# First norm of a conditioned encoder layer: h made by VectorE and ScalarE, c spread by TensorE

**Trace summary.** The page is one execution under the profiler, slowest core; times in us unless marked ns, Lnnn a source line. Parts: engine busy times, 40 slices in busy tenths (PEclk is TensorE's granted clock), DMA queues, the critical chain, the costliest instruction groups (busy, mean ns, idle before and its releaser), DMA issues.

```text
span 979.2 us, 8798 instructions; the slowest of 8 cores (967.5 to 979.2 us)
## 1 busy us (share of the span) xinstructions
PE 761.1 (78%) x3226; PEld 547.7 (56%) x3226; DVE 776.0 (79%) x847; ACT 469.3 (48%) x538; POOL 72.4 (7%) x51
## 2 busy tenths in 40 slices
PE   5177877888778797887979589788888788777776
PEld 2055655566656597765756455555555555445544
DVE  0898989977677676776889999788888778877886
ACT  4211212672020232332369467666666666666664
POOL 0750001000000027100001200000000000000000
PEclk9579999989999998998889889999999999999999
DMA  9949999999999999999998999999999999999992
GB/s 278 345 149 322 328 334 327 346 339 342 329 345 341 332 334 340 342 337 343 313 294 287 339 339 341 325 345 343 340 335 342 342 336 338 339 341 333 342 330 102
DMA packets 44602, 315.74 MB, mean 322 GB/s; under 512 B 4912, under 2 KB 5184, under 8 KB 6800
## 3 DMA queue, kind: packets, MB, share of 16 engines
q1 hardware_dynamic: 43776, 312.18, 94.8%
q0 software_dynamic: 784, 3.01, 0.9%
HBM read 314.65 MB, written 0.52 MB: 322 GB/s over the span
## 4 chain that ended last, share of the span: by engine, by line
DMA 48%; PE 28%; DVE 16%; ACT 4%; issue 3%; SPq 1%; POOL 1%; DVEq 0%; ACTq 0%; POOLq 0%
DMA raw<-in_w_gu 18%; DMA raw<-in_w_in 17%; DMA raw<-in_w_down 10%; DVE w_lo L877 7%; PE PS L367 4%; DVE raw L884 4%; ACT w_hi L659 3%; PE PS L368 3%; DMA raw<-in_w_ada 2%; PE PS L430 2%; PE PS L383 2%; PE PS L431 2%; PE PS L432 2%; PE PS L392 1%; PE PS L394 1%
## 5 line engine op out<-in xcount | busy, mean ns | idle before, releaser
L659 ACT ACTIVATE w_hi<-raw 128x1024 fp32r<-128x1024 f32 x391 | 395.6, 1051 | 403.0 <-DMA raw<-in_w_in 271.4
L877 DVE TENSOR_TENSOR w_lo<-raw,w_hi 128x1024 fp32r<-128x1024 f32 x391 | 467.8, 1234 | 124.3 <-ACT w_hi L659 122.6
L884 DVE CUSTOM_DVE_ANT_0 raw<-raw,cs 128x2048 f32<-128x2048 f32 x96 | 225.0, 2355 | 23.5 <-DMA raw<-in_w_ada 22.9
L367 PE MATMUL PS<-w_hi,h 128*128 128x512 f32 x352 | 158.0, 449 | 57.1 <-DVE w_lo L877 56.4
L368 PE MATMUL PS<-w_lo,h 128*128 128x512 f32 x352 | 141.6, 402 | 0.0
L367 PEld LDWEIGHTS PS<-w_hi,h 128*128 128x128 f32 x352 | 67.5, 192 | 123.7 <-DVE w_lo L877 86.6
L367 PE MATMUL PS<-w_hi,f_parts 128*128 128x512 f32 x176 | 78.4, 446 | 30.1 <-DVE w_lo L877 29.7
L392 PE MATMUL PS<-Hs,w_hi 128*128 128x512 f32 x128 | 56.0, 438 | 49.0 <-DVE w_lo L877 48.9
L368 PEld LDWEIGHTS PS<-w_lo,h 128*128 128x128 f32 x352 | 68.2, 194 | 8.9
L430 PE MATMUL PS<-w_hi,Hs 128*128 128x512 f32 x128 | 53.2, 416 | 24.7 <-DVE w_lo L877 24.7
L368 PE MATMUL PS<-w_lo,f_parts 128*128 128x512 f32 x176 | 70.3, 399 | 0.0
(11 more groups left out here) (167 smaller groups left out, 908.6 us busy)
## 6 DMA issues: line engine op xcount, KB each, us to landing
raw<-in_w_ada SPq DMA_DIRECT2D x96, 1024.0 KB, 17.6
raw<-in_w_gu SPq DMA_DIRECT2D x88, 1024.0 KB, 19.9
raw<-in_w_in SPq DMA_DIRECT2D x48, 1024.0 KB, 16.8
raw<-in_w_down SPq DMA_DIRECT2D x42, 1024.0 KB, 20.2
raw<-in_w_out SPq DMA_DIRECT2D x16, 1024.0 KB, 7.9
xh<-in_x SPq DMA_DIRECT2D x4, 1024.0 KB, 12.4
late<-in_bias_da POOLq DMA_DIRECT2D x1, 2048.0 KB, 24.2
raw<-in_w_down SPq DMA_DIRECT2D x3, 512.0 KB, 17.8
```

Source lines behind the costliest of these rows:

```text
L367: pe.matmul(bank(b), stationary(k), hi, start=k == 0, stop=False)
L659: act.activation(w_hi[:, hi_half(n)], raw[:, raw_half(n)], ACT.Copy).then_inc(hi_made, 1)
L877: dve.tensor_tensor(w_lo[:, raw_half(n)], raw[:, raw_half(n)], w_hi[:, hi_half(n)].bitcast(F32), ALU.subtract)\
L884: dve.tensor_tensor_reduce(raw[:, a:a + UNIT], raw[:, a:a + UNIT], cs[:, :], 1.0, 0.0, ALU.mult, ALU.add, modp[:, b:b + 1]).then_inc(ada_d ...
```

**Old kernel.**

| what | value |
| --- | --- |
| time, median of 3 runs | 979.95 us (978.31 to 980.16) |
| span of the profiled execution | 979.2 us (slowest of 8 cores, 967.5 to 979.2 us) |
| PE (TensorE matmul) busy | 761.1 us, 78% |
| DVE (VectorE) busy | 776.0 us, 79% |
| ACT (ScalarE) busy | 469.3 us, 48% |
| POOL (GpSimd) busy | 72.4 us, 7% |
| DMA | 315.74 MB, mean 322 GB/s |
| chain that ended last | DMA 48%, PE 28%, DVE 16%, ACT 4%, issue 3% |

**Reference program.**

```python
cs  = silu(c)                                    # c: (1, 2048)
mod = cs @ w_ada + b_ada                         # w_ada: (2048, 6 * 2048)
sh1, sc1, g1, sh2, sc2, g2 = split(mod, 6)
h   = rms_norm(x, norm1_g) * (1 + sc1) + sh1     # x: (512, 2048)
proj = h @ w_in                                  # q, k, v of two groups of heads
# neighbourhood attention and differential attention on proj, then
x   = x + g1 * (concat(groups) @ w_out)
h2  = rms_norm(x, norm2_g) * (1 + sc2) + sh2
x   = x + g2 * ((silu(h2 @ w_gate) * (h2 @ w_up)) @ w_down)
return rms_norm(x, final_g)                      # all in float32
```

**Patch.** The row of c is loaded first, into one partition of `cs`. TensorE multiplies it with a row of ones, which puts it on all 128 partitions in four banks of PSUM, and ScalarE takes the Silu from there, ahead of the squares of x. GpSimd's sixteen products of x with `rstd1` are gone: VectorE makes x * s1 * rstd1 in one instruction, ScalarE adds the shift while it makes the high part, and VectorE adds the shift again in the instruction that makes the low part.

```diff
+            sp.dma_start(cs[0:1, :], c).then_inc(c_in, 16)
             for i in range(4):
                 sp.dma_start(xh[:, 4 * i * S:4 * (i + 1) * S], x[i]).then_inc(x_in[i], 16)
-            sp.dma_start(cs[:, :], c.rearrange("a d -> (a d)").partition_broadcast(P)).then_inc(c_in, 16)
...
             pe.wait_ge(const_made, 1)
+            pe.wait_ge(c_in, 16)
+            for j in range(4):
+                last = pe.matmul(bank(4 + j), ones[0:1, :], cs[0:1, j * NCOL:(j + 1) * NCOL], start=True, stop=True)
+            last.then_inc(c_spread, 1)
...
+            act.wait_ge(c_spread, 1)
+            act.activation(cs[:, :], PS[:, 4 * NCOL:8 * NCOL], ACT.Silu).then_inc(cs_made, 1)
             for i in range(4):
                 act.wait_ge(x_in[i], 16)
                 cols = slice(4 * i * S, 4 * (i + 1) * S)
                 act.activation(sq_x[:, cols], xh[:, cols], ACT.Square).then_inc(sq_made, 1)
-            act.wait_ge(c_in, 16)
-            act.activation(cs[:, :], cs[:, :], ACT.Silu).then_inc(cs_made, 1)
             act.wait_ge(const_made, 2)
             act.wait_ge(sq_summed, 1)
             inverse_root(bank(0), rstd1[:, :], root1[:, :], D, log1_made, rstd1_made, 1)
             for k in range(KT):
                 split_hi(H_KDA + k)
-                act.wait_ge(h_full, k + 1)
-                act.activation(hk(k, 0), xk(k), ACT.Copy).then_inc(h_hi, 1)
+                act.wait_ge(t1_made, k + 1)
+                act.activation(hk(k, 0), xk(k), ACT.Identity, bias=sh1[:, k:k + 1]).then_inc(h_hi, 1)
...
-            def make_h(k):
+            def make_t1(k):
                 dve.wait_ge(s1_made, 2 * k + 2)
-                dve.wait_ge(xn_made, k + 1)
-                dve.tensor_scalar(xk(k), xk(k), s1[:, k:k + 1], sh1[:, k:k + 1], ALU.mult, ALU.add).then_inc(h_full, 1)
+                dve.scalar_tensor_tensor(xk(k), xk(k), s1[:, k:k + 1], rstd1[:, :], ALU.mult, ALU.mult).then_inc(t1_made, 1)
 
             def make_h_lo(k):
                 dve.wait_ge(h_hi, k + 1)
-                dve.tensor_tensor(hk(k, 1), xk(k), hk(k, 0).bitcast(F32), ALU.subtract).then_inc(h_lo, 1)
+                dve.scalar_tensor_tensor(hk(k, 1), xk(k), sh1[:, k:k + 1], hk(k, 0).bitcast(F32), ALU.add, ALU.subtract)\
+                    .then_inc(h_lo, 1)
                 split_lo(H_KDA + k)
...
-                make_h(k)
+                if k == 0:
+                    dve.wait_ge(rstd1_made, 1)
+                make_t1(k)
...
-            pool.wait_ge(rstd1_made, 1)
-            for k in range(KT):
-                pool.tensor_tensor(xk(k), xk(k), rstd1[:, :], ALU.mult).then_inc(xn_made, 1)
```

More of the change, by code:

```diff
@@ L213, in layer @@
             sem("cs_made"), sem("par_made"), sem("lam_dot"), sem("lam_exp"), sem("lam_made")
-        sq_made, sq_summed, log1_made, rstd1_made, xn_made = \
-            sem("sq_made"), sem("sq_summed"), sem("log1_made"), sem("rstd1_made"), sem("xn_made")
-        s1_made, h_full, h_hi, h_lo = sem("s1_made"), sem("h_full"), sem("h_hi"), sem("h_lo")
+        sq_made, sq_summed, log1_made, rstd1_made, c_spread = \
+            sem("sq_made"), sem("sq_summed"), sem("log1_made"), sem("rstd1_made"), sem("c_spread")
+        s1_made, t1_made, h_hi, h_lo = sem("s1_made"), sem("t1_made"), sem("h_hi"), sem("h_lo")
         own_made, rest_made = sem("own_made"), sem("rest_made")
```

**Predicted.** In the first sixteen steps, transfers that VectorE must release were taken as the bound. 12.7 + 3.1 = 15.8 us, less 2 us, gave 980 - 13.8 = 966 us, 8 in 10 between 961 and 973 us; faster 0.93.

**After the run.** The edit saved 1.1% of the run time.

| what | before | after |
| --- | --- | --- |
| time, median | 979.13 us (975.25 to 980.16, 4 runs) | 967.67 us (963.86 to 973.05, 4 runs) |
| ratio | 1 | 0.989 (95% interval 0.9857 to 0.9922) |
| span of the profiled execution | 979.2 us | 965.7 us (957.1 to 965.7 us by core) |
| POOL busy | 72.4 us | 40.6 us |
| HBM read | 314.65 MB | 313.61 MB |

The kernel became 1.1% faster. The run of 973.05 us was a slow one, with four cores at a granted clock of 0.78 to 0.80, and the ratio leaves it out.

What follows compares the result with a forecast made beforehand.

Steps and rivals of the forecast that it cites:

- the term of c: Start of the kernel: one row replaces the 1 MB broadcast of c, so the first w_ada blocks land 3.1 us earlier.
- the one for h: First sixteen steps: without GpSimd's products VectorE frees the ring in time, regaining about 12.7 us, before 2 us taken off.
- the transfers had a hole: From 50 to 70 us: 123 GB/s against 338, ring full, VectorE slowed by GpSimd's products; about 12.7 us lost.
- 2 us for a ring that fills once: First steps: 2 us taken off, as VectorE begins about 7 us behind the transfers and the ring may fill once.
- the delay of the first square: Start, ScalarE: four matmuls and the Silu ahead of the squares delay the first by about 1 us; others wait for x.
- the other side: Start: c's row lands 17.6 us after issue, root slips 10 us or more; near 983 us; same 0.04, slower 0.03.
- the second tensor operand: VectorE's scaling of h: 0.69 instead of 0.55 us, some 0.14 us a step, 2 us in all, mostly hidden.
- no later stretch would win the hole back: After the 50 to 70 us stretch: no later stretch shows spare rate to win back the lost 12.7 us.

**Why the time was right and the term of c wrong.**

The main cause of the gain is that GpSimd's sixteen products no longer run beside VectorE and slow it while it empties the ring of weight slots. With the new h alone, c loaded as before, the kernel takes 968.39 us against 980.66 us, ratio 0.9872 (0.9852 to 0.9891), which is as much as the whole change gives (967.67 us against 979.13 us, 0.989). The prediction, 966 us, lay 1.7 us below the measured time. That it lay so close is partly luck: of its two terms the one for h came out, if anything, larger than forecast, and the one for c gave nothing.

- **That the transfers had a hole because VectorE freed the ring too late, and that GpSimd's products made it late: right.** The hole is the stretch from 50 us on in which the kernel before moved far less than later (123 GB/s from 50 to 70 us on one core). Put back on a scratch tile, with nobody waiting for them, sixteen products of the same size take the whole gain away: 982.49 us against 980.66 us, ratio 1.0031 (1.0012 to 1.005), and a core moves 4.47 MB from 50 to 80 us instead of the 8.96 MB of the changed kernel. In that stretch a dot (the instruction that reduces a block of w_ada) takes 3.36 us for 2.28 us and a split of a half block 2.28 us for 1.22 us. So the passing of tiles from engine to engine was not the main cost. It may have a small share: the row of c with the old h, whose products VectorE does wait for, took 985.09 us, 2.6 us more, with intervals that just overlap.
- **That it is GpSimd's reading: shown here as far as products and fills go, and not forecast.** When GpSimd fills a scratch tile for the same 33 us and reads nothing, the dots stay at 2.29 us and the kernel takes 970.41 us, ratio 0.9898. The Trainium skill, page "SBUF — State Buffer", section "Who interferes with whom", says that a VectorE instruction with two SBUF inputs contends with a GpSimd instruction that reads SBUF, not with one that only writes it, and calls the shared ports an exclusive lock; both runs agree. The extra time also fits taking turns instead of a slower rate: it is 1.01, 1.06 and 1.08 us on instructions of 0.74, 1.22 and 2.28 us, and the products on the scratch tile take 3.2 us beside the dots and 1.6 us beside shorter instructions. On core 7 sixteen instructions of VectorE are slowed by the sixteen products; averaged over the cores the fourth scaling of h comes 15 us later than in the changed kernel (69.3 us for 54.3 us). The old scaling of h, with one tensor operand, was slowed too, 1.45 us for 0.55 us.
- **The size of that term, 12.7 us less 2 us for a ring that fills once: if anything too small.** The new h alone measured 12.3 us (980.66 less 968.39 us), 10.7 to 14.5 us by the interval of its ratio, so the forecast of 10.7 us stands at its edge. With the root (the inverse root of the norm, `rstd1`) on time the ring hardly fills: 9.87 MB move from 50 to 80 us, 0.33 MB or 1.0 us less than 340 GB/s would move.
- **That c as one row gives 3.1 us: the step that failed.** By itself it made the kernel slower, 985.09 us against 980.66 us (ratio 1.005), and on top of the new h it gave nothing that can be told from zero (ratio 0.9869 with it, 0.9872 without). The 1 MB is saved, and the first dot does start 3.1 us earlier (23.2 us for 26.3 us). But the prediction put the delay of the first square at about 1 us and let it end there, since the other squares wait for x. The spreading takes 7.16 us and the Silu 1.88 us, so the first square starts 4.4 us later on average. The other squares do keep up, and the last ends at 19.5 us for 19.6 us before. What the prediction left out is TensorE: its 32 passes that sum the squares take 16.3 us from the first square on in both kernels, so the root ends 4.4 us later (33.8 us for 29.4 us). VectorE stands still after its first two dots, and the ring gives the saving back as a larger hole (8.96 MB from 50 to 80 us, against 9.87 MB with the new h alone). With the Silu moved behind the squares, all else as changed, the sum begins at 10.1 us instead of 13.4 us, the Silu runs while TensorE sums, the root ends at 30.5 us and the kernel takes 964.01 us, against 967.53 us of the changed kernel in the same rounds: 3.5 us, about the forecast of the term.
- **That the other side would come from a late root: the right place, by the wrong way.** The prediction had the root late because c might land late. The row lands before 2.5 us; what makes the root late is the work between the row and the first square, and it costs 4.4 us of root, not 10.
- **That the second tensor operand costs VectorE little: right, at twice the size.** The scaling takes 0.75 us (0.55 us before; 0.69 us was forecast), and the low part 0.75 us for 0.69 us. That is about 4 us over sixteen steps, where 2 us were forecast; with the new h alone a core moves 13.16 and 13.17 MB in the two stretches of 40 us up to 160 us, before 13.06 and 13.33 MB, so they stay hidden behind the transfers.
- **That no later stretch would win the hole back: borne out.** How many MB a core is ahead of the kernel before at 160 us (with 1.05 MB added where c is one row), as time at 340 GB/s, agrees with the measured difference of the whole kernel within 3 us in all seven profiles: 11.9 us for 12.5 us with the new h alone, -3.3 us for -4.9 us with the row of c alone, 15.6 us for 17.4 us with the Silu moved.

Two sets of runs of the changed kernel gave 0.989 and 0.9869, that is 10.8 and 12.8 us by the ratio; differences of that size between kernels of different sets are not read as differences here.

**What to carry to other kernels.**

Where the transfers set the time, a hole in the GB/s row is the sum to go for, and it is traced back by what frees the buffers: here VectorE, whose large instructions each grew by about 1 us while GpSimd read SBUF. Before an earlier load or a saved megabyte is booked as a gain, follow what now stands ahead of the first long wait of the engine that frees the buffers, and through every engine of that chain: here the last square was on time, but TensorE's sum takes its 16.3 us from the first square on, so a late first square made the root late in full. Terms are best measured one by one even when the sum comes out, since one that is too small can hide one that is wrong.

**What the chip showed that was not expected.**

- Four float32 matmuls that contract a single row (1 x 512 each, eight passes) took 7.16 us at the start of the kernel, about 0.9 us a pass; the 32 passes over 128 rows that follow took 16.12 us, 0.5 us a pass. A pass over one row was not shorter than a pass over 128 rows. The granted clock is 1.00 (2.4 GHz) in both stretches; why the first passes are the longer ones stays open.
- VectorE lost about the same time on each instruction beside GpSimd's products, whatever its length: 1.08 us on one of 2.28 us, 1.08 us on one of 0.75 us, 1.06 us on one of 1.22 us. A fill by GpSimd cost it nothing that the rows show.
